# Scanning every second chunk of keys backwards in a stick-breaking attention

## The edit

In chunks at an odd distance from the diagonal, the scan writes columns 511 down to 0 of its row of BP and starts from column 512, where the chunk before ended. The next chunk starts forward from column 0, where the backward one ended. So no column is copied, and the subtraction of such a chunk reads both operands backwards. The first column of a diagonal unit is set by GpSimd three units earlier, behind the subtraction of that unit.

```diff
-                                      c0=ii * 128 if diag else 0, first=diag, last=j == 3))
+                                      c0=ii * 128 if diag else 0, first=diag, last=j == 3, back=(j - group(b)) % 2 == 1))
...
+            elif x["back"]:
+                dve.tensor_tensor_scan(out=P3[:, ii, 0:512][:, ::-1], data0=PS[u % 3][:, :], data1=MASK,
+                                       initial=P3[:, ii, 512:513], op0=ALU.mult, op1=ALU.bypass) \
+                    .then_inc(*done("p_made", u))
             else:
-                dve.wait_ge(*at("car_made", u - 4))
                 dve.tensor_tensor_scan(out=P3[:, ii, 1:513], data0=PS[u % 3][:, :], data1=MASK,
...
+        def whole(u):
+
+            x = units[u]
+            if u >= 4:
+                pool.wait_ge(*at("a_made", u - 4))
+            pool.memset(P3[:, x["ii"], x["c0"]:x["c0"] + 1], 1.0).then_inc(*done("one_made", u))
+
         def shares(u):
             x = units[u]
             ii, c0 = x["ii"], x["c0"]
             if x["diag"]:
-                if u >= 4:
-                    pool.wait_ge(*at("a_made", u - 4))
-                pool.memset(P3[:, ii, c0:c0 + 1], 1.0).then_inc(*done("car_made", u, "one"))
-                pool.wait_ge(*at("car_made", u, "one"))
-            else:
-                pool.wait_ge(*at("car_made", u - 4))
+                pool.wait_ge(*at("one_made", u))
             pool.wait_ge(*at("p_made", u))
             if u >= 3:
                 pool.wait_ge(*at("a_turned", u - 3))
-            pool.tensor_tensor(out=AA[u % 3][:, c0:], in0=P3[:, ii, c0:512], in1=P3[:, ii, c0 + 1:513],
-                               op=ALU.subtract).then_inc(*done("a_made", u))
-            if not x["last"]:
-                pool.wait_ge(*at("a_made", u))
-                pool.tensor_copy(out=P3[:, ii, 0:1], in_=P3[:, ii, 512:513]).then_inc(*done("car_made", u))
+            before, left = P3[:, ii, c0:512], P3[:, ii, c0 + 1:513]
+            if x["back"]:
+                before, left = P3[:, ii, 1:513][:, ::-1], P3[:, ii, 0:512][:, ::-1]
+            pool.tensor_tensor(out=AA[u % 3][:, c0:], in0=before, in1=left, op=ALU.subtract).then_inc(*done("a_made", u))
+            if u + 3 < n_u and units[u + 3]["diag"]:
+                whole(u + 3)
...
+        for u in range(3):
+            whole(u)
```

## What the kernel has to compute

```python
z = jnp.einsum('bthd,bshd->bhts', qb, kb).astype(jnp.float32) * scale
causal = s_pos[None, :] < t_pos[:, None]
log_beta = jnp.where(causal, jax.nn.log_sigmoid(z), -jnp.inf)
log_1m = jnp.where(causal, jax.nn.log_sigmoid(-z), 0.0)
suffix = lax.cumsum(log_1m, axis=3, reverse=True) - log_1m
a = jnp.exp(log_beta + suffix)
outs.append(jnp.einsum('bhts,bshd->bthd', a, vb))
```

## Baseline

| what | value |
|---|---|
| time, median of 3 runs | 2629.19 us (2627.83 to 2630.24) |
| profiled execution, its time and span | 2629.28 us and 2628.2 us |
| busy: TensorE, VectorE, ScalarE, GpSimd | 2214.1, 1654.7, 1080.5, 1211.6 us |
| chain of waits by engine | TensorE 59%, GpSimd 15%, issue 10%, VectorE 9% |
| GpSimd's copies of a carried column (L1311) | 384, 76.0 us |
| GpSimd's first columns (L1300) | 256, 27.7 us |
| GpSimd's subtraction waiting for L1300, 1400 to 2540 us | 35.7 us, 133 times |
| from 1380 to 1511 us, busy of 131.00: TensorE, VectorE, ScalarE, GpSimd | 96.77, 108.15, 91.30, 104.03 us |
| from 1643 to 1774 us, busy of 131.00: the same | 108.74, 97.59, 73.95, 100.59 us |

### Its profile

How to read it: one execution, slowest core, us unless ns; L and a number is a source line. 1 busy time by engine, 2 the same in 40 slices (tenths; PEclk the granted TensorE clock), 3 DMA queues, 4 the chain that set the end, 5 groups by cost and what they waited for, 6 DMA issues and landing times.

```text
span 2628.2 us, 43545 instructions; the slowest of 8 cores (2618.0 to 2628.2 us)
## 1 busy us (share of the span) xinstructions
PE 2214.1 (84%) x11636; PEld 1051.2 (40%) x11636; DVE 1654.7 (63%) x2236; ACT 1080.5 (41%) x1978; POOL 1211.6 (46%) x1896
## 2 busy tenths in 40 slices
PE   0899999999999999999967778787877778788774
PEld 0344444444444444444433334343333334343331
DVE  0377456845575457643278877866677778877553
ACT  1233033302331134113266656655366566555341
POOL 2132002201220022003287878776577877777564
PEclk9999999999999999999989899899999899899987
DMA  7244454445444444444411134353722414435554
GB/s 177 44 69 72 64 83 79 66 74 91 68 70 80 73 73 73 74 74 70 74 30 29 19 48 66 53 82 61 109 45 36 61 27 62 63 61 81 97 110 96
DMA packets 62104, 183.02 MB, mean 70 GB/s; under 512 B 6832, under 2 KB 9136, under 8 KB 61872
## 3 DMA queue, kind: packets, MB, share of 16 engines
q0 software_dynamic: 52080, 162.22, 39.4%
q1 hardware_dynamic: 9792, 18.02, 2.3%
HBM read 334.03 MB, written 8.39 MB: 130 GB/s over the span
## 4 chain that ended last, share of the span: by engine, by line
PE 59%; POOL 15%; issue 10%; DVE 9%; ACT 4%; DMA 1%; POOLq 0%; DVEq 0%; SPq 0%; ACTq 0%
POOL MISC L1307 9%; PE ps L588 8%; PE ps L641 8%; PE ps L618 7%; PE ps L624 7%; PE ps L761 6%; PE ps L654 4%; POOL SQQ L1234 4%; PE ps L771 3%; DVE BP L1121 3%; PE ps L781 3%; PE ps L724 2%; PE ps L710 1%; PE ps L740 1%; PE ps L691 1%
## 5 line engine op out<-in xcount | busy, mean ns | idle before, releaser
L1307 POOL TENSOR_TENSOR MISC<-BP 128x512 bf16<-128x512 f32 (+3 forms) x640 | 596.2, 935 | 169.4 <-DVE BP L1117 54.2
L1207 POOL DMA_DIRECT2D RING<-wts x336 | 186.9, 557 | 907.3 <-PE ps L641 223.5
L1121 DVE TENSOR_TENSOR_SCAN BP<-ps,BP,CST 128x512 f32<-128x512 f32 x384 | 474.1, 1269 | 75.4 <-POOL BP L1311 37.4
L904 ACT ACTIVATE ps<-ps 128x512 f32<-128x512 f32 (+3 forms) x640 | 329.6, 525 | 148.1 <-PE ps L710 145.8
L710 PE MATMUL ps<-XK,MISC 128*128 128x512 bf16 (+3 forms) x640 | 234.8, 370 | 114.0 <-DVE BP L1121 74.9
L724 PE MATMUL ps<-CST,MISC 128*128 128x128 bf16 x2176 | 240.2, 229 | 95.4 <-POOL MISC L1307 92.8
L1234 POOL TENSOR_TENSOR SQQ<-SQQ 128x512 f32<-128x512 f32 x168 | 220.2, 1311 | 194.2 <-ACT SQQ L836 193.8
L919 ACT COPY HTO<-ps 128x1024 bf16<-128x1024 bf16 (+1 forms) x320 | 271.8, 849 | 10.5 <-PE ps L724 9.9
L761 PE MATMUL ps<-HTA,RING 128*128 128x512 bf16 x1024 | 256.0, 398 | 15.0 <-ACT SI L948 10.8
L724 PEld LDWEIGHTS ps<-CST,MISC 128*128 128x128 bf16 x2176 | 162.9, 101 | 245.4 <-issue 188.0
L641 PE MATMUL ps<-XK,RING 128*128 128x512 bf16 x1024 | 229.7, 387 | 11.6 <-DVE XK L1058 11.6
(11 more groups left out here) (91 smaller groups left out, 3277.1 us busy)
## 6 DMA issues: line engine op xcount, KB each, us to landing
RING<-wts POOLq DMA_DIRECT2D x240, 512.0 KB, 5.2
RING<-wts POOLq DMA_DIRECT2D x96, 320.0 KB, 4.5
H<-x SPq DMA_DIRECT2D x32, 256.0 KB, 13.1
y<-H SPq DMA_DIRECT2D x32, 256.0 KB, 5.2
SQQ<-pT POOLq DMA_DIRECT2D x4, 512.0 KB, 8.8
WP<-pT POOLq DMA_DIRECT2D x8, 256.0 KB, 7.5
HTO<-bs SPq DMA_DIRECT2D x2, 512.0 KB, 13.6
WP<-wst POOLq DMA_DIRECT2D x2, 256.0 KB, 15.6
```

The source lines that it names most:

```text
L904: act.activation(out=z, in_=z, func=AF.Sigmoid, scale=-float(SCALE)).then_inc(*done("sn_made", u))
L1121: dve.tensor_tensor_scan(out=P3[:, ii, 1:513], data0=PS[u % 3][:, :], data1=MASK, initial=P3[:, ii, 0:1], op0=ALU.mult, op1=ALU.bypass) \
L1307: pool.tensor_tensor(out=AA[u % 3][:, c0:], in0=P3[:, ii, c0:512], in1=P3[:, ii, c0 + 1:513], op=ALU.subtract).then_inc(*done("a_made", u))
```

## Expected

The prediction took GpSimd to set the pace in query groups with many key chunks in layers 2 and 3. Copies 32 us, early first columns 8 and sigmoid wait 5 made 45 us: 2584 us, range 2562 to 2610.

## On the chip

Faster: a run takes 2.8% less time than it did.

The changed kernel takes 2555.82 us (median of four executions, 2555.5 to 2556.61) against 2629.19 us for the kernel before. The ratio is 0.9722, with a 95% interval of 0.9703 to 0.9741: 73 us faster. The profiled execution's span is 2555.0 us. (One execution of the kernel before, and some of the experiments' kernels, ran slower with a lower granted clock on one die or both; medians and ratios here leave those out.)

A forecast was written before the change was run, and what follows sets the result against it.

The forecast's parts named there:

- GpSimd sets the pace and VectorE's scan becomes the next limit: Attention of layers 2 and 3, many key chunks: GpSimd takes 1.40 us a unit; without copies, VectorE's 1.27 us scan limits.
- 225 units at 0.14 us, 32 us for the copies: Subtractions' 9% of the whole chain, 237 us or some 225 units, each gaining about 0.14 us without copies: 32 us.
- little comes from later query groups: Later query groups in attention have fewer chunks and more TensorE projection work, so little gain comes from there; no size given.
- early first columns are worth 8 us: Setting first columns three units early on GpSimd gives about 8 us of the 35.7 us that subtractions wait behind them.
- VectorE's wait for the gate's sigmoid goes down: VectorE idles 10.1 us in four heads before the gate's sigmoid; less GpSimd lag gives perhaps 5 us over the kernel.
- The danger named, a slow backward operand: Backward subtractions might take 2.0 us, not 1.05, on some 150 chain units, ending near 2700 us; slower overall had 0.08.

## Looking back

### Why the forecast had the mechanism and missed the size

**The main cause.** The change takes time from GpSimd, which held up most units in the first two query groups of each attention layer: there the subtraction started more than 0.35 us after its scan had ended in 255 of the 320 units of later chunks (chunks behind the diagonal one) before, and in 73 after (median of the cores by group, added up). Where GpSimd worked without a pause in chunks with a copy, a unit took 1.40 us: 1.04 us of subtraction, and the rest a one-column copy that waits for the subtraction, with the gaps around it. With an idle copy of the same kind put back behind each of the 384 subtractions that had one, the kernel took 2602.02 us in place of 2555.82, though no other engine waited for it. That is 46 of the 73 us. The early first columns alone, with the copies kept, give the other 26 us (2601 us, ratio 0.990).

**That GpSimd sets the pace and VectorE's scan becomes the next limit: right.** The subtraction's share of the whole chain of waits fell from 9% to 2%, and in the first query group of layer 2 on core 0 the scans now hold 27.5% of the chain and the subtraction 4.2%, where the subtraction held 36.6% before. In the first groups the subtraction started a median of 1.4 us after its scan had ended in the kernel before, and of 0.2 us in the kernel after.

**The forecast's failed step: 225 units at 0.14 us, 32 us for the copies.** The mechanism held, and this term of the sum was half of what it measured: without the copies, and with the first columns set in place as before, the kernel took 2563 us, 65 us less than before. Both factors were too small.

- The price was the pitch of 1.40 us less the scan's duration of 1.27 us (0.13 us by those numbers, taken as 0.14). But scans in a row start every 1.18 to 1.20 us, as each starts before the recorded end of the one before it. The limit is the start-to-start pitch, and 1.40 less 1.20 is 0.20 us.
- The number was the subtraction's 9% of the chain, divided by its duration. The chain names only the step that ended last at each point, and 384 copies went. 65 us over 384 copies are 0.17 us each. By query group in the traces of that kernel, the first two groups of each layer became 52 us shorter with 320 copies gone, and the third groups 10.5 us with 64: 0.16 us a copy in both. That is an average. How the gain is spread over the units stays open: in the kernel before only some 108 of the 384 subtractions of later chunks started 1.36 to 1.46 us after the one ahead of them.

**That little comes from later query groups: wrong for the second, right in size for the third and fourth.** With the whole change the second groups gained 10.9 and 16.8 us of 170.1 and 174.5 us, the third 4.3 and 3.0, the fourth about nothing. So 36 of the 71 us that the traces give by group lie outside the first group of each layer, and the third groups gained as much per copy as the others when the copies went alone. Matmul lines led the chain over the whole kernel, but in the second group GpSimd still held units up: in 1520 to 1640 us on core 0 before, the subtraction was the chain's leading line of work with 14.4%, and 5.2% in 1510 to 1640 us after.

**That early first columns are worth 8 us: right only on top of the missing copies.** Put back in place with the copies gone, they cost 7 to 8 us. Set early with the copies kept, they give 26 us. The two parts alone give 65 and 26 us, 91 in sum, and together 73: both work off the same lag of GpSimd. In the first group of layer 2 the subtraction started a median of 1.42 us after its scan had ended before, 0.96 us with early first columns alone, 0.21 us with the copies gone alone, and 0.21 us with both. A sum over the terms depends on their order.

**That VectorE's wait for the gate's sigmoid goes down: right, and small.** It fell from 10.1 to 7.2 us in a stretch of 100 us, and from 76.5 to 65.6 us in the whole kernel; how much of that is time was not separated.

**The danger named, a slow backward operand: did not come.** A backward scan took 1268 ns on average in the whole kernel and a forward one of a later chunk 1263 ns; subtractions of 512 columns had a median of 1.04 us either way.

**What stays open.** TensorE's granted clock rose from 0.951 to 0.961 over the slowest core's span. In the first query group of layer 2 it was 0.87 before and 0.90 after, a mean between its levels of 1.2 and 2.4 GHz, and TensorE's waits for the subtraction before a transpose fell from 92.8 to 8.5 us. Steadier work and a higher clock came together, and no run separates them. Nor is it known where the 12 us go that the idle copies cost when they don't wait for the subtraction.

### What to carry to other kernels

Where an engine paces a stage, price a small dependent instruction by the change of the start-to-start pitch, not by its duration: here 0.18 us of copy cost 0.40 us of GpSimd's pitch (1.40 against about 1.0 us for two subtractions in a row). Compare that pitch with the next engine's pitch, also start to start. Once it is no longer above it, further savings on the first engine bring less, and the values of two savings don't add: here the early first columns were worth 26 us while the copies were there and 8 us without them. To learn whether a removed instruction paid by its time or by its wait, put back an idle one that no other engine waits for.

### What the runs showed of the hardware

- A wait of a GpSimd instruction for the one before it cost more here than the small instruction itself. An idle copy of 0.18 us behind each of 384 subtractions costs 46 us with a wait for the subtraction and 12 us without; its start moves from 1.17 to 0.98 us after the subtraction's start. The Trainium skill, GPSIMD Engine Reference, section 2.1 (Instruction dispatch), says that completion "gates whatever *waits on the instruction's semaphore*; it does not hold back the next Pool instruction". The traces agree: the copy without a wait starts about 0.06 us before the subtraction's recorded end.
- A first column set early took hardly any of GpSimd's time here. Subtractions of 1.04 us with a set of 0.10 us between them start 1.02 us apart in the kernel that only sets them early, core 0:

```profile
1457.57 0.10 POOL L1298 MEMSET BP<- 128x1 f32 x1
1457.62 1.04 POOL L1311 TENSOR_TENSOR MISC<-BP 128x512 bf16<-128x512 f32 x1
1458.60 0.10 POOL L1298 MEMSET BP<- 128x1 f32 x1
1458.64 1.05 POOL L1311 TENSOR_TENSOR MISC<-BP 128x512 bf16<-128x512 f32 x1
```

- Scans of 128x512 from PSUM to SBUF took 1268 ns backward in memory and 1263 ns forward, and two in a row overlap in the records. VectorE's instructions of the kernel after, core 3, in order of time (start us, us, engine, line, operation and count):

```profile
1422.31 2.45 DVE L1120 TENSOR_TENSOR_SCAN BP<-ps,BP,CST 128x512 f32<-128x512 f32 x2
1424.67 4.78 DVE L1124 TENSOR_TENSOR_SCAN BP<-ps,BP,CST 128x512 f32<-128x512 f32 x4
1429.37 3.60 DVE L1120 TENSOR_TENSOR_SCAN BP<-ps,BP,CST 128x512 f32<-128x512 f32 x3
```

Four scans from 1424.67 to the next start at 1429.37 are 1.18 us each, while one lasts 1.26 us.
